# Splitting expert weights two k-tiles per operation, in three pairs of buffers

### Which function is being tuned?

```python
def expert_block(args):
    xblk, e = args
    gt = jnp.minimum(xblk @ w_gate[e] + b_gate[e], SWIGLU_LIMIT)
    up = jnp.clip(xblk @ w_up[e] + b_up[e], -SWIGLU_LIMIT, SWIGLU_LIMIT)
    hid = (up + 1.0) * (gt * jax.nn.sigmoid(SWIGLU_ALPHA * gt))
    return hid @ w_down[e] + b_down[e]
```

### Which lines change?

In the expert loop one operation of ScalarE writes the high parts of two neighbouring k-tiles (128x2048), and one of VectorE their low parts. It waits for the buffers of both tiles and raises its semaphore by two when both are written. The six split buffers become three pairs; the order of the last two is turned, so that they are neighbours too. The sigmoid moves from behind tile 12 to behind tile 11; VectorE's low part of tile 18 moves from ahead of the hidden product to behind it, as tile 19 was; the row scaling moves from ahead of the round's last prefetched tile to behind it. TensorE's program is as it was.

```diff
@@ -134,7 +134,12 @@
         def split_w(c, part):
 
             i = c % NSPLIT
-            return wsp[:, (i + 2) % 4, part] if i < 4 else wsp_b[:, 5 - i, part]
+            return wsp[:, (i + 2) % 4, part] if i < 4 else wsp_b[:, i - 4, part]
+
+        def split_pair(c, part):
+
+            i = c % NSPLIT
+            return wsp[:, (i + 2) % 4:(i + 2) % 4 + 2, part] if i < 4 else wsp_b[:, 0:2, part]
 
         gain_row, sq_scr = xn[:, 0], xn[:, 1]
         row_buf = [chan[:, a:a + 2, :].rearrange("p a t -> p (a t)") for a in (8, 10, 12, 14)]
@@ -1043,16 +1048,24 @@
             act.wait_ge(codes_ready, 1)
             n_more = act.value_load(nblocks[0:1, 1:2], min_val=E - 1, max_val=MAXB - 4)
 
+            def hi_pair(c, n):
+
+                m = (GM + c % SPLIT // KT) % 3
+                if c < SPLIT and c % KT == 0:
+                    act.wait_ge(w_in_slot[2 * m], n * 16 + (base[m] + 16))
+                if c == SPLIT:
+                    act.wait_ge(w_in_slot[2 * GM], n * 16 + (base[GM] + 32))
+                act.wait_ge(split_used, n * SPLIT + (c + 2 - NSPLIT))
+                act.activation(split_pair(c, 0), ring[:, m, c % KT:c % KT + 2], ACT.Copy).then_inc(hi_ready, 2)
+
             def expert_hi(n, last=False):
 
-                for c in range(NSPLIT, 13):
-                    hi_free(c, n)
-                    hi(c, n)
+                for c in range(NSPLIT, 12, 2):
+                    hi_pair(c, n)
                 act.wait_ge(split_used, n * SPLIT + KT)
                 act.activation(gs, ps[:, 0:2, :].rearrange("p b f -> p (b f)"), ACT.Sigmoid, scale=1.702).then_inc(sg_ready, 1)
-                for c in range(13, 22):
-                    hi_free(c, n)
-                    hi(c, n)
+                for c in range(12, 22, 2):
+                    hi_pair(c, n)
 
                 for i in range(2):
                     act.wait_ge(hidt_done, n * 2 + (i + 1))
@@ -1063,9 +1076,8 @@
                     act.activation(x_hi[:], xt, ACT.Copy).then_inc(xhi_ready, 1)
                 else:
                     act.activation(g_stack, ps[0:3 * E, 6, :], ACT.Copy).then_inc(xhi_ready, 1)
-                for c in range(22, SPLIT):
-                    hi_free(c, n)
-                    hi(c, n)
+                for c in range(22, SPLIT, 2):
+                    hi_pair(c, n)
 
             def scaled_rows(n, dst):
 
@@ -1076,14 +1088,9 @@
 
             with act.Fori(0, n_more) as n:
                 expert_hi(n)
-                for c in range(NSPLIT):
-                    if c == NSPLIT - 1:
-                        scaled_rows(n, y_sb)
-                    hi_free(SPLIT + c, n)
-                    if c == 0:
-                        act.wait_ge(w_in_slot[2 * GM], n * 16 + (base[GM] + 32))
-                    act.activation(split_w(c, 0), ring[:, GM, c], ACT.Copy).then_inc(hi_ready, 1)
-
+                for c in range(SPLIT, SPLIT + NSPLIT, 2):
+                    hi_pair(c, n)
+                scaled_rows(n, y_sb)
             expert_hi(n_more, last=True)
             act.wait_ge(gain_in, 16 * 4)
             act.wait_ge(split_used, n_more * SPLIT + (SPLIT - NSPLIT + 1))
@@ -2087,15 +2094,21 @@
                 link(ins)
                 dve.tensor_tensor(g_parts[:, :, 2 * E:3 * E], g_parts[:, :, 2 * E:3 * E], g_parts[:, :, 0:E], ALU.subtract).then_inc(iota_ready, 1)
 
+            def lo_pair(c, n):
+
+                dve.wait_ge(hi_ready, n * SPLIT + (c + 2))
+                dve.tensor_tensor(split_pair(c, 1), ring[:, (GM + c % SPLIT // KT) % 3, c % KT:c % KT + 2], split_pair(c, 0),
+                                  ALU.subtract).then_inc(lo_ready, 2)
+
             def expert_lo(n, last=False):
 
-                for c in range(NSPLIT, 13):
-                    lo(c, n * SPLIT + (c + 1))
+                for c in range(NSPLIT, 12, 2):
+                    lo_pair(c, n)
 
                 dve.wait_ge(sg_ready, n + 1)
                 dve.tensor_tensor(gs, ps[:, 0:2, :].rearrange("p b f -> p (b f)"), gs, ALU.mult).then_inc(gs_ready, 1)
-                for c in range(13, 19):
-                    lo(c, n * SPLIT + (c + 1))
+                for c in range(12, 18, 2):
+                    lo_pair(c, n)
 
                 for i in range(2):
                     hs = slice(i * 512, (i + 1) * 512)
@@ -2111,20 +2124,18 @@
                     dve.wait_ge(hidhi_ready, n * 2 + (i + 1))
                     dve.tensor_tensor(hid_lo[:, i * 512:(i + 1) * 512], ps[:, 2 + i], hid_hi[:, i * 512:(i + 1) * 512], ALU.subtract).then_inc(hidlo_ready, 1)
                     if i == 0:
-                        lo(19, n * SPLIT + 20)
-                lo(20, n * SPLIT + 21)
-                lo(21, n * SPLIT + 22)
+                        lo_pair(18, n)
+                lo_pair(20, n)
 
                 if not last:
                     dve.wait_ge(xhi_ready, n + 2)
                     dve.tensor_tensor(x_lo[:], xt, x_hi[:], ALU.subtract).then_inc(xlo_ready, 1)
-                for c in range(22, SPLIT):
-                    lo(c, n * SPLIT + (c + 1))
+                lo_pair(22, n)
 
             with dve.Fori(0, n_more) as n:
                 expert_lo(n)
-                for c in range(NSPLIT):
-                    lo(c, n * SPLIT + (SPLIT + c + 1))
+                for c in range(SPLIT, SPLIT + NSPLIT, 2):
+                    lo_pair(c, n)
 
             gate_table()
             expert_lo(n_more, last=True)
```

### Where does the old version spend its time?

One profiled execution on the slowest core, in us unless ns is written; L12 is line 12 of the kernel. 1 busy time (PEld: TensorE's weight loads), 2 busy tenths in 40 slices (PEclk: granted clock), 3 DMA queues, 4 the chain that ended last, 5 costly groups with the idle time before them and its releaser, 6 DMA issues.

```text
span 1738.1 us, 24427 instructions
## 1 busy us (share of the span) xinstructions
PE 1664.3 (96%) x8001; PEld 1367.4 (79%) x8001; DVE 1435.6 (83%) x1546; ACT 1273.5 (73%) x1456; POOL 496.4 (29%) x569
## 2 busy tenths in 40 slices
PE   5999899899899999999999999999999999999996
PEld 3778598787768888888888888888888888888885
DVE  3558796663348999999999999999999999999997
ACT  4554474454445788888888888888888888888885
POOL 3354461200023422223232232222322222222223
PEclk9999999999999999999999999999999999999999
DMA  7212200052024999999999999999999999999992
GB/s 253 103 37 93 84 1 2 25 194 97 8 102 194 375 363 383 380 355 384 362 385 383 353 376 368 382 380 356 369 376 379 375 364 363 379 381 361 375 355 107
DMA packets 53385, 476.19 MB, mean 274 GB/s; under 512 B 9991, under 2 KB 11144, under 8 KB 28770
## 3 DMA queue, kind: packets, MB, share of 16 engines
q1 hardware_dynamic: 42000, 450.69, 64.0%
q0 software_dynamic: 11152, 24.92, 6.3%
q10 hardware_dynamic: 194, 0.06, 0.0%
HBM read 461.24 MB, written 23.08 MB: 279 GB/s over the span
## 4 chain that ended last, share of the span: by engine, by line
PE 63%; DVE 16%; issue 13%; ACT 6%; POOL 1%; DMA 0%; ACTq 0%; DVEq 0%; POOLq 0%
PE ps L1569 19%; PE ps L1527 18%; PE ps L1147 10%; DVE wsp L1920 6%; PE ps L1318 4%; PE ps L1554 2%; ACT extra L1052 2%; PE ps L1502 2%; DVE extra L2109 1%; DVE extra L2107 1%; DVE wsp_b L1920 1%; DVE wf L1639 1%; PE ps L1252 1%; PE ps L1240 1%; PE ps L1409 1%
## 5 line engine op out<-in xcount | busy, mean ns | idle before, releaser
L1920 DVE TENSOR_TENSOR wsp<-ring,wsp 128x1024 fp32r<-128x1024 f32 x512 | 600.8, 1221 | 32.2 <-ACT wsp L1007 32.1
L1007 ACT ACTIVATE wsp<-ring 128x1024 fp32r<-128x1024 f32 x388 | 386.8, 1053 | 68.7 <-PE ps L1513 53.4
L589 POOL TENSOR_TENSOR guard<-guard 1x1 f32<-1x1 f32 x190 | 127.4, 670 | 772.3 <-ACT extra L1075 309.0
L1527 PE MATMUL ps<-wsp,x_hi 128*128 128x512 f32 x1152 | 308.1, 389 | 0.0
L1920 DVE TENSOR_TENSOR wsp_b<-ring,wsp_b 128x1024 fp32r<-128x1024 f32 x256 | 301.7, 1221 | 0.0
L1527 PEld LDWEIGHTS ps<-wsp,x_hi 128*128 128x128 f32 x1152 | 216.1, 188 | 45.7 <-issue 0.5
L1007 ACT ACTIVATE wsp_b<-ring 128x1024 fp32r<-128x1024 f32 x194 | 202.3, 1059 | 24.7 <-PE ps L1527 12.0
L1527 PE MATMUL ps<-wsp,x_lo 128*128 128x512 f32 x576 | 177.5, 389 | 0.0
L1639 DVE TENSOR_TENSOR wf<-ring,wf 128x1024 fp32r<-128x1024 f32 x64 | 81.3, 1273 | 106.0 <-ACT wf L707 106.0
L707 ACT ACTIVATE wf<-ring 128x1024 fp32r<-128x1024 f32 x80 | 84.3, 1056 | 112.0 <-PE ps L1147 62.5
L1147 PE MATMUL ps<-act_hi,wf 128*128 128x512 f32 x512 | 161.5, 397 | 2.6 <-DVE wf L1639 2.0
(11 more groups left out here) (382 smaller groups left out, 2951.9 us busy)
## 6 DMA issues: line engine op xcount, KB each, us to landing
ring<-in_w_gate_dram SPq DMA_DIRECT2D x32, 4096.0 KB, 15.0
ring<-in_w_up_dram SPq DMA_DIRECT2D x32, 4096.0 KB, 13.9
ring<-in_w_down_dram SPq DMA_DIRECT2D x32, 4096.0 KB, 13.0
ring<-in_w_in_dram SPq DMA_DIRECT2D x6, 2048.0 KB, 12.5
ring<-in_w_ckv_dram SPq DMA_DIRECT2D x4, 2048.0 KB, 10.2
ring<-in_w_out_dram SPq DMA_DIRECT2D x2, 2048.0 KB, 10.5
ring<-in_w_cq_dram SPq DMA_DIRECT2D x2, 2048.0 KB, 10.0
ring<-in_w_co_dram SPq DMA_DIRECT2D x2, 2048.0 KB, 10.0
```

The costliest lines, as they stand in the source:

```text
L589: return pool.tensor_tensor(guard[:, i:i + 1], guard[:, 0:1], guard[:, 0:1], ALU.mult)
L1007: act.activation(split_w(c, 0), ring[:, m, k], ACT.Copy).then_inc(hi_ready, 1)
L1527: last = pe.matmul(ps[:, 2 * j + i], xp[:, k * P:(k + 1) * P], split_w(c, part)[:, i * 512:(i + 1) * 512], start=False, stop=(k == KT - 1 ...
L1920: dve.tensor_tensor(split_w(c, 1), ring[:, (GM + c // KT) % 3, c % KT], split_w(c, 0), ALU.subtract).then_inc(lo_ready, 1)
```

### What were the times without the change?

| | |
|---|---|
| median of 3 runs | 1742.11 us (1738.88 to 1742.91) |
| the profiled execution | 1739.81 us, its span 1738.1 us |
| TensorE matmul busy | 1664.3 us (96%) |
| VectorE busy | 1435.6 us (83%) |
| ScalarE busy | 1273.5 us (73%) |
| the costliest group: VectorE, the low part of a tile, x512 and x256 | 600.8 us and 301.7 us, mean 1221 ns |
| ScalarE, the high part of a tile, x388 | 386.8 us, mean 1053 ns |
| granted TensorE clock | 0.995 of full speed |

### What was predicted before the run?

TensorE nearly sets the expert loop's time, VectorE is nearly as full, and pairing shrinks buffer slack from about 4.6 us to 1. Losses of about 2.3 us per expert, in 31 rounds and the last block, add 72 us: 1814 us, range 1772 to 1845.

### What happened to the run time?

Slower: a run takes 4.2% more time than it did.

The kernel took 1814.13 us (median of four runs, 1812.35 to 1815.86); the kernel before took 1741.59 us beside it. The ratio is 1.0419, with a 95% interval of 1.0401 to 1.0437: slower by 4.2%, or 72.5 us.

A forecast was written before the change was run, and what follows sets the result against it.

The forecast's parts named there:

- the late `hid_hi`: Half activations: two pairs, about 4.0 us, ahead of hid_hi, ending near 1024.1 not 1023.0; 1.4 us lost per expert.
- the loop's head: Row scaling and table load both stand between pairs 4-5 and 6-7; the latter arrives about 0.4 us late.
- behind the sigmoid: In the expert loop, the pairs behind the sigmoid lose as much again as the pair at the loop's head.
- the 2.3 with which it went on: All losses together, about 2.3 us per expert, in 31 rounds and the last block: 72 us.
- The joined operations save under 0.1 us each.: Splitting on VectorE and ScalarE: one joined operation should save under 0.1 us against two single tiles.
- VectorE's chain behind it: Behind hid_hi VectorE has three pairs, x_lo and two halves of hid_lo, an estimated 9.1 us.
- TensorE's old wait of about 0.6 us per round: Rival: if three pairs cover everything, saved fixed costs remove this wait, giving 1723 us; chance of faster 0.04.

### Why was the prediction right?

The total was forecast as 1814 us and measured as 1814.13. The mechanism held, but the agreement to a tenth of a microsecond is luck. The forecast put three losses on each expert: 1.4 us for the late `hid_hi` (the rounded activations that TensorE needs for the down product), 0.4 us at the loop's head and 0.4 us behind the sigmoid. That is 2.2 us, not the 2.3 with which it went on; 2.2 us in 32 blocks would have given 1812 us. The round measured 2.26 to 2.30 us longer, and inside the first loss two errors of 0.3 to 0.4 us cancelled (next list, second point).

The main cause is that TensorE gets its weights later when they are handed on by pairs, in a loop where TensorE is nearly always busy. With the new program order kept but both engines back at one tile per operation and six single buffers, the kernel took 1731.5 us; the pairing therefore costs 83 us. From there, stepwise and in this order: buffers that come back in twos cost 30 us (1761.8), ScalarE's joined operation on top of that 6 us (1767.8), and VectorE's joined operation the last 46 us (1814.1). In another order the shares differ: VectorE's joined operation alone costs 39 us over the single tiles (1770.6).

Point by point:

- *The joined operations save under 0.1 us each.* Right. A joined operation of VectorE takes 2.28 us in the timeline against 2.35 us for two in a row, and one of ScalarE 1.92 against 2.0.
- *`hid_hi` comes late behind two of ScalarE's pairs; VectorE's chain behind it (two halves of `hid_lo`, `x_lo` and three pairs) lasts 9.1 us; then TensorE needs 2.7 us, and the round ends 1.4 us later.* Right in mechanism and in sum. From the moment TensorE released ScalarE to the end of `hid_hi`'s first half it took 4.2 us, not the 4.5 forecast (two pairs took 3.72 us, not 4.0), against 3.45 before. VectorE's chain took 9.0 us, and TensorE's last two tiles 3.07 us, not 2.7. TensorE lost 1.03 us ahead of the down product and 0.86 us within it, but gained 0.48 us at the transposes ahead of it: 1.41 us. With `hid_hi` moved ahead of the second pair, and nothing else changed, the kernel took 1769.0 us.
- *The loop's head loses 0.4 us, because the row scaling and the table load now both stand between two of ScalarE's pairs; the pairs behind the sigmoid lose as much again.* Right in size. TensorE lost 0.44 us at tiles 6 and 7, behind the head, and 0.46 us at tiles 12 to 15, behind the sigmoid. In the trace the row scaling (1.25 us) and the table load (1.28 us) do stand between the two pairs, and VectorE waits 2.09 us there; no run moved the row scaling back by itself.
- *TensorE's old wait of about 0.6 us per round, for the hidden product, would go only if three pairs covered everything, and would then give 1723 us.* This step failed, though it did not move the sum. The wait went although the pairs did not cover: TensorE gained 0.48 us there. The change's order is a gain of its own, and a smaller one than 0.6 us a round: single tiles in the new order took 1731.5 us, 9 us less than the kernel before, with a round of 35.72 us for 36.00. The trace points to VectorE's tile 18, which no longer stands ahead of the hidden product; the three moves were not run one by one.

The two causes are not independent, and the forecast did not say how they share the loss: ScalarE's lateness and VectorE's long operations stand one behind the other. With VectorE alone back at single tiles the kernel took 1767.8 us, with ScalarE alone 1770.6 us: each engine's half of the pairing taken back gives some 44 to 46 us, and both together 83, less than the sum. With `hid_hi` moved ahead of the second pair and VectorE by single tiles, but ScalarE's pairs still in place, the kernel took 1746.2 us, 15 us more than with single tiles on both.

A page of the Trainium skill holds the argument for such a change: "VectorE: DVE Perf Modes", section "The TRN2 errata — SBUF-src ops pay a fixed extra latency per instruction", says that a large tile pays the fixed cost once and many small ones pay it each, about 150 cycles of 0.96 GHz. The trace agrees on the single operation (2287 ns against twice 1221, so 155 ns saved), but where two single operations are queued their overlap leaves half of that to save: 2.28 us for the joined one against 2.35 for the two.

### What carries over to other kernels?

Joining two operations of a producer saves a fixed cost and pays for it with latency: the consumer gets the first piece only when both are made. Here, where the consumer was nearly always busy and the buffers few, the price was 83 us for less than 0.1 us saved per operation. Count the ring in hand-overs: make, split and use of one piece against what the ring covers, and then look for the work that is queued in program order between the pieces (here `hid_hi`, the row scaling and the table load), because the shrunken slack ends there first. Keep the waits on buffers as fine as the consumer's releases (waiting in twos alone cost 30 us here), and move urgent work ahead of the prefetch (one moved line gave back 45 us of the 72.5).

### What did the runs show of the hardware?

TensorE pays for a late tile beyond the stop itself. In the changed kernel it stopped ahead of the pairs for tiles 6 and 7 and for tiles 22 and 23; the tile behind the first of each started 1.49 us and 1.51 us later, where tiles follow each other every 1.36 us otherwise. The granted clock was 1.00 of full speed in the expert loop (560 to 1811 us), the upper of its two levels, 2.4 GHz, so it is not the clock. Each late tile thus costs some 0.13 to 0.15 us on top of the stop. The trace points to the weight loads. In the stream the first load of a tile starts 0.23 us ahead of its first matmul (1036.86 and 1037.09), beside the matmuls of the tile before; behind both stops the load and the matmul start together (1072.53 and 1060.63). Tile 18 lost as much without a plain stop: its load came at 1054.49, its matmul at 1054.50, 1.38 us behind tile 17, and tile 19 followed 1.51 us later. No run tests this by itself.

A table load of ScalarE delays the next function by its own 1.28 us only: in the changed kernel a pair ended at 1036.10, the load ran from 1036.12 to 1037.40, and the sigmoid started at 1037.41. The page "ScalarE: Activation LUTs" of the Trainium skill, section "What ACT_TABLE_LOAD costs", gives the same 1283 ns and adds about 1380 ns for a drain. This trace shows no such gap, neither ahead of the sigmoid nor at the loop's head, and the measurement decides.
